# Moving row scalings from VectorE to GpSimd and starting attention one unit earlier in a two-block fp32 kernel

## The diff under test

Three edits. The scaling of the `gb`, `ga`, `qkv` and `sg` units by R2 (72 operations on 128x256) goes from VectorE, right after the join, to GpSimd, which has the same operation in `scale`. The 16 scalings of X by R3 go from VectorE in the turns MG to YO to GpSimd in the turns F0+4 to F0+19. The attention steps start one turn earlier; GpSimd's first step moves into the turn of VectorE's step before it, so the first two of GpSimd's and of TensorE's later steps come two turns earlier, and the copies of the attention output start at SG+10 instead of SG+12.

```diff
-AT_PE, AT_ACT, AT_DVE, AT_POOL = (1, 6, 9), (2, 3, 8, 10), (2, 4, 7), (5, 7)
+AT_PE, AT_ACT, AT_DVE, AT_POOL = (0, 4, 7), (1, 2, 6, 8), (1, 3, 5), (3, 5)
@@ scalar_program
-                if u in (SG + 12, SG + 13):
-                    for j in range(4 * (u - SG - 12), 4 * (u - SG - 12) + 4):
+                if u in (SG + 10, SG + 11):
+                    for j in range(4 * (u - SG - 10), 4 * (u - SG - 10) + 4):
                         act.wait_ge(s_av, 4)
                         act.activation(ZB[:, j, 0:256], O[:, j, :], ACT.Copy).then_inc(s_zoh, 1)
@@ vector_program, evac
                     ring_free(q)
                     join(u, b[:, :])
-                if st in ("gb", "ga", "qkv", "sg") and part == 1:
-                    if u == F0:
-                        dve.wait_ge(s_rc, 1)
-                    dve.wait_ge(s_join, BANK[u] + 1)
-                    dve.tensor_tensor(b[:, :], b[:, :], R2[:, :], ALU.mult).then_inc(s_scl, 1)
@@ vector_program (the copies of O move as in scalar_program)
-                if MG <= u < YO:
-                    dve.tensor_tensor(X[:, u - MG, :], X[:, u - MG, :], R3[:, :], ALU.mult).then_inc(s_xs, 1)
@@ pool_program, evac
-                if st in ("wq", "u") and part == 1:
+                if st in ("wq", "u", "gb", "ga", "qkv", "sg") and part == 1:
                     if u == WQ:
                         pool.wait_ge(s_rcp, 2)
+                    if u == F0:
+                        pool.wait_ge(s_rc, 1)
                     scale(u, b[:, :], R2)
@@ pool_program
+                if F0 + 4 <= u < F0 + 20:
+                    m = u - F0 - 4
+                    pool.wait_ge(s_zi, 16)
+                    pool.tensor_tensor(X[:, m, :], X[:, m, :], R3[:, :], ALU.mult).then_inc(s_xs, 1)
```

## The program it belongs to

```python
def second_block(x, ...):
    h = rmsnorm_2(x, g_pre_mix[l])
    proj = jnp.einsum('bsd,de->bse', h, w_in[l]) + b_in[l]
    q, k, v, glu_a, glu_b, gate_sb, gate_cv = jnp.split(proj, offs, axis=-1)
    o_sb = stick_breaking_attention(q, k, v)          # 8 heads of 128
    o_sb = o_sb @ w_sb_out[l]
    u = glu_a * jax.nn.sigmoid(glu_b)
    u = causal_depthwise_conv(u, w_dw[l], b_dw[l])    # 31 taps, 1024 channels
    u = jax.nn.silu(layernorm(u, g_conv_ln[l], b_conv_ln[l]))
    o_cv = u @ w_conv_out[l]
    merged = jax.nn.sigmoid(gate_sb) * o_sb + jax.nn.sigmoid(gate_cv) * o_cv
    y = merged @ w_o[l]
    x = x + rmsnorm_2(y, g_post_mix[l])
    ...                                               # MLP

def stick_breaking_attention(q, k, v):                # for a block of queries
    z = (q @ k.T) * scale
    log_1m = jnp.where(mask, log_sigmoid(-z), 0.0)
    suffix = cumsum(log_1m, reverse=True) - log_1m
    a = jnp.where(mask, exp(log_sigmoid(z) + suffix), 0.0)
    out = a @ v
```

## Where the time went without the edit

| what | value |
|---|---|
| median of 3 runs (lowest to highest) | 3267.09 us (3264.85 to 3272.75) |
| the profiled execution's own time | 3267.09 us |
| its span in the trace | 3265.2 us |
| mean granted TensorE clock | 0.991 |
| PE busy | 3179.5 us (97%) |
| VectorE (DVE) busy | 2187.7 us (67%) |
| ScalarE (ACT) busy | 1696.1 us (52%) |
| GpSimd (POOL) busy | 681.1 us (21%) |

### Profiler output for the unedited kernel

The page is one execution under the profiler, slowest core; times in us unless marked ns, Lnnn a source line. Parts: engine busy times, 40 slices in busy tenths (PEclk is TensorE's granted clock), DMA queues, the critical chain, the costliest instruction groups (busy, mean ns, idle before and its releaser), DMA issues.

```text
span 3265.2 us, 46958 instructions
## 1 busy us (share of the span) xinstructions
PE 3179.5 (97%) x18222; PEld 2769.3 (85%) x18222; DVE 2187.7 (67%) x2996; ACT 1696.1 (52%) x2625; POOL 681.1 (21%) x694
## 2 busy tenths in 40 slices
PE   7999989999999999999999999999998999999998
PEld 6788878888888888888888888888887888888887
DVE  7856999864655555564655569999675855555564
ACT  5554457654544445454545655566656444444454
POOL 1332421331312223131312420000241100000003
PEclk9999999999999999999999999999999999999999
DMA  6465556666666656566665665555665456666664
GB/s 213 149 197 179 180 167 213 227 201 207 185 213 187 213 187 212 186 200 197 186 212 187 187 185 169 168 171 179 190 191 175 160 189 188 192 188 192 188 190 139
DMA packets 177709, 615.35 MB, mean 188 GB/s; under 512 B 18128, under 2 KB 34896, under 8 KB 176080
## 3 DMA queue, kind: packets, MB, share of 16 engines
q1 hardware_dynamic: 157824, 572.59, 55.6%
q10 hardware_dynamic: 19664, 39.76, 3.4%
HBM read 593.41 MB, written 18.87 MB: 188 GB/s over the span
## 4 chain that ended last, share of the span: by engine, by line
PE 76%; DVE 15%; issue 4%; ACT 3%; POOL 2%; DMA 0%; ACTq 0%; DVEq 0%; POOLq 0%
PE G L404 50%; PE G L405 25%; DVE lo L1002 6%; DVE CV L1310 2%; DVE oneB L1285 1%; DVE tS L1062 1%; ACT hi L631 1%; DVE tS L1008 1%; DVE oneA L1287 1%; ACT oneB L808 0%; POOL tS L1494 0%; DVE ZA L1333 0%; POOL X L1514 0%; POOL acc L1519 0%; DVE oneB L1290 0%
## 5 line engine op out<-in xcount | busy, mean ns | idle before, releaser
L404 PE MATMUL G<-ZA,hi 128*128 128x512 f32 x5120 | 1818.7, 400 | 29.6 <-DVE lo L1002 11.8
L1002 DVE TENSOR_TENSOR lo<-raw,hi 128x1024 fp32r<-128x1024 f32 x1088 | 1398.8, 1306 | 296.9 <-ACT hi L631 296.3
L405 PE MATMUL G<-ZA,lo 128*128 128x256 f32 x5120 | 1435.1, 280 | 0.0
L404 PE MATMUL G<-ZB,hi 128*128 128x512 f32 x3568 | 1251.8, 397 | 5.1 <-DVE ZB L1298 4.0
L404 PEld LDWEIGHTS G<-ZA,hi 128*128 128x128 f32 x5120 | 967.8, 189 | 262.7 <-DVE lo L1002 13.8
L631 ACT ACTIVATE hi<-raw 128x1024 fp32r<-128x1024 f32 x1088 | 1121.1, 1052 | 76.5 <-DMA raw<-in_pv 37.0
L405 PE MATMUL G<-ZB,lo 128*128 128x256 f32 x3584 | 1000.8, 279 | 0.0
L405 PEld LDWEIGHTS G<-ZA,lo 128*128 128x128 f32 x5120 | 971.3, 190 | 0.4
L404 PEld LDWEIGHTS G<-ZB,hi 128*128 128x128 f32 x3568 | 669.8, 188 | 168.7 <-DVE lo L1002 3.3
L638 ACT ACTIVATE tA<-G 128x256 f32<-128x256 f32 x559 | 212.9, 381 | 960.5 <-PE G L405 959.7
L405 PEld LDWEIGHTS G<-ZB,lo 128*128 128x128 f32 x3584 | 675.3, 188 | 0.0
(11 more groups left out here) (271 smaller groups left out, 1376.0 us busy)
## 6 DMA issues: line engine op xcount, KB each, us to landing
raw<-in_pu SPq DMA_DIRECT2D x256, 512.0 KB, 3.7
raw<-in_pv SPq DMA_DIRECT2D x256, 512.0 KB, 4.2
raw<-in_w_in SPq DMA_DIRECT2D x192, 512.0 KB, 3.6
raw<-in_w_up SPq DMA_DIRECT2D x128, 512.0 KB, 4.3
raw<-in_w_down SPq DMA_DIRECT2D x128, 512.0 KB, 4.3
raw<-in_w_out SPq DMA_DIRECT2D x32, 512.0 KB, 3.6
raw<-in_wq SPq DMA_DIRECT2D x32, 512.0 KB, 3.6
g_scratch<-stage ACTq DMA_DIRECT2D x16, 1024.0 KB, 4.8
```

What stands on the lines that cost most here:

```text
L404: pe.matmul(G[:, 0:512], hi[h % NW][:, k % 8, :], Z[:, k, :], start=first, stop=False, skip_group_check=True)
L405: m = pe.matmul(G[:, 0:256], lo[h % NRAW][:, k % 8, :], Z[:, k, 0:256], start=False, stop=last, skip_group_check=True)
L1002: dve.tensor_tensor(lo[r][:, :, :], raw[r][:, :].rearrange("p (k n) -> p k n", k=8), hi[w][:, :, :].bitcast(F32), ALU.subtract).then_inc(s ...
```

## A guess before measuring

VectorE was taken as nearly full, TensorE just behind, with PE's 8.19 us idle bounding the gain. 8.19/2 less 1 gave about 3 us (0.1%), hence 3264 us, between 3256 and 3274 us.

## On the chip

New time over old: 1.0062, so slower.

The change makes the kernel slower: 3287.64 us median (3286.53 to 3292.03, 5 runs) against 3267.09 us; the ratio is 1.0062, 95% interval 1.0046 to 1.0078, or 20 us. The profiled execution took 3288.59 us, its span 3286.8 us.

What follows compares the result with a forecast made beforehand.

Steps and rivals of the forecast that it cites:

- The bound: From 1870 to 2430 us, PE's 8.19 us of idle time limits the gain, but for a microsecond or two of lowered clock.
- the 1.4 us wait for a join: A named PE wait, taken with the 5.9 us for attention's exponentials as a sign that VectorE runs behind.
- half of the relief stays: Of 0.43 us a unit taken off VectorE by 72 scalings, about 0.2 us stays, removing perhaps half of 8.19 us.
- win nothing: The X scalings come off VectorE where TensorE does not wait, so they gain no time.
- its GpSimd sum: 72 + 16 operations of 740 ns, 65 us of GpSimd time, will stretch some VectorE work.
- the lost slack: Earlier attention takes one turn between VectorE's step and TensorE's suffix sums, which may give back a microsecond.
- The way to be slower: GpSimd locks VectorE out for most of 65 us; TensorE stops some 3 us in each of four pairs: about 3279 us.

## Looking back

### Why the prediction was wrong

**Main cause.** GpSimd and VectorE take turns at SBUF in this stage. The R2 scaling that leaves VectorE saves it 0.45 us a turn; the same scaling on GpSimd waits for VectorE's first weight remainder (`lo`) to end, then runs while the second one is held up, 0.53 us longer for the pair (2.35 to 2.89 us). VectorE's turn went from 5.54 to 5.63 us where it was to get shorter, and to 6.12 us in the turns in which GpSimd also scaled X. VectorE set the pace there already, so it fell further behind TensorE, which stopped for attention's masked operand for 17.4 us and for q, k, v for 4.0 us, and then worked at the lower clock for a while. The stage took 348.3 us instead of 327.0 us (one trace each).

Two runs show it. With the moved operations cut to 8 of 256 columns (the other columns are left unscaled), all else as in the change, the pair of `lo` took 2.36 us, the turn 5.09 us and the stage 319.3 us. With the old kernel kept whole and 72 unread GpSimd multiplications added, the pair took 2.77 us, the turn 5.97 us and the stage 348.2 us; the agreement of this last figure with 348.3 is chance, as VectorE kept its scalings there.

The Trainium skill states this in "SBUF — State Buffer", section "Who interferes with whom": VectorE and GpSimd share a pair of SBUF ports, held for a whole instruction while the other blocks, and a VectorE operation with two inputs in SBUF contends with GpSimd's reads. The trace agrees: 1.65 us for a scaling that takes 0.74 us by itself, and 0.53 us on the pair of `lo`.

**The bound was about right, in part by luck.** PE idled for 8.19 us in this stage, and that was given as the most that could be won, but for a microsecond or two of lowered clock. With GpSimd's operations cut to 8 columns the stage gained 7.7 us in its one trace; the whole time does not show it (ratio 0.9996, interval 0.9971 to 1.0021). Only 3.9 us of the 7.7 are idle time that went (7.8 to 3.9 us from ScalarE's square root to VectorE's sum); the other 3.8 us are shorter busy time of PE, whose granted clock stayed at 1.00 there. And the 1.4 us wait for a join, read as a sign that VectorE runs behind, comes as the stage begins and stayed 1.4 us with the short operations.

**The step that failed: half of the relief stays.** The prediction saw the 0.42 us scaling that lasted 1.82 us beside a GpSimd operation of 1.83 us, and still took the loss at half of the gain, about 0.2 us a unit to VectorE's good. That was a guess where the row suggested a rule: the operations did not slow each other in part, one waited for the other. The trace of before had eight such rows, one for each of attention's GpSimd operations (1.82 to 1.85 us). By that rule a 740 ns operation put where VectorE works without a gap costs it up to 740 ns, against 425 ns saved. Measured, it cost 0.53 us: the net was -0.08 us a turn instead of +0.2, and -0.58 us in the turns with X. The range ended at 3274 us; the median was 3287.64 us.

The Trainium skill says of VectorE and GpSimd, in "Perfetto Trace Analysis", section "Optimizing Scalar/DVE Operations", that "offloading operations between those two might not help." Here it cost 14.6 us of stage with the R2 scalings alone (ratio 1.0040, interval 1.0017 to 1.0063).

**A path that was charged nothing: from the join to ScalarE.** The scaled tile now comes from GpSimd, and later. In four turns, one for each pair of heads, ScalarE works through three steps of attention and sets the pace. With the R2 scalings alone it began them 2.24 us behind the start of VectorE's join instead of 0.96 us, and each of these turns grew by 1.27 to 1.28 us (6.89 to 8.17 us in one): 5.1 of the 14.6 us that this run lost.

**X: half right.** It was said that these 16 operations come off VectorE where TensorE does not wait, and win nothing. That holds. But they were also moved in time, into the full stage. Added to the R2 scalings they lengthened it by 7.0 us (348.6 against 341.6 us, one trace each), some 0.45 us in each of 16 turns. Moved alone they cost 4.7 us, at another place: with nothing to wait for, GpSimd did 13 of the 16 back to back as the stage began. The prediction had them in its GpSimd sum and charged nothing for their place.

**Attention slots: about right.** A microsecond was allowed for the lost slack. The new slots alone lengthened the stage by 1.8 us (ratio 1.0007, interval 0.9979 to 1.0036): TensorE's stop moves from the exponentials to the suffix sums. With both scalings on GpSimd the new slots made no difference, 348.3 us with them and 348.6 without.

**The way to be slower was named, at too small a chance and size.** Lockout for most of GpSimd's time, with 3 us of stop in each of four pairs of heads, was priced at 3279 us and given 0.17 together with all else. The stops at attention were 21.4 us in all, against 6.2 us before, and PE was busy for 6.4 us longer, about what the lowered clock costs, which that sum left out.

**Left open.** Of the 14.6 us of the R2 scalings alone, the four turns above are 5.1 us and one turn at the end of the stage is 1.1 us (4.41 to 5.51 us). Nearly all of the rest is 46 turns that grew by 0.07 to 0.32 us each, where the plain turn gave 0.08 us. In some of them VectorE itself waits for the scaled tile (0.63 us in one, a turn of 6.20 instead of 5.94 us). GpSimd's mask for attention, queued behind a scaling and itself locked out (2.8 us instead of 1.85), delays TensorE; what it costs was not measured by itself.

### What to carry to other kernels

Before moving an elementwise operation from VectorE to GpSimd, look for one place in the trace where both work on SBUF at once: if one of them lasts as long as the other, charge up to the whole GpSimd operation against the gain. In this kernel GpSimd could have helped the full VectorE only in VectorE's gaps, or beside work that does not stretch. Ask also who waits for the moved result: a turn in which ScalarE sets the pace grew by all of the delay. And an operation that is free in an idle stage is not free when it is pulled forward into a full one.

### What the runs showed of the hardware

- A GpSimd operation on 8 columns took 1.11 us beside a VectorE operation of 1.2 us, and 0.20 us where VectorE stood idle: the length of a GpSimd row contains its wait, so its mean says how often it met VectorE, not how much it works.
- The lock also holds VectorE's two-input multiply-add: a tap of the convolution took 485 ns at the median and 970 ns at most, beside the X scaling. VectorE's join, which reads one operand from PSUM, took 0.41 us while GpSimd scaled X without a gap for 11.30 us, and a `lo` just before it 1.64 instead of 1.23 us.
- Attention's suffix-sum matmuls took 379 ns at the median before and 634 ns after. Behind the stop of 8.3 us the granted clock was 0.50 (1.2 GHz, from 2017 to 2019 us) and the first two took 1.22 us together; behind a stop of 2.0 us it was 1.00 (from 2149.5 to 2151 us) and they took 0.70 us, as the first two did before.
